# Sample attention interleaved with the prompt's attention pairs, the gate products moved behind both

### What does this kernel compute?

```python
h = x @ w_in                # q latent, kv latent, rope key, retention q k v gate, branch gates ga and gb
A = latent attention        # prompt: causal, 8 heads; sample: over the paged cache
B = retention, group norm, swish gate
x = LN1(alpha*x + (sigmoid(ga) * A @ w_attn_out + sigmoid(gb) * B @ w_ret_out) @ w_o)
x = LN2(alpha*x + ConvFFN(x))
# sample attention, per sample and head (absorbed form):
q_abs = q_nope @ w_uk;  s = (q_abs . c_past + q_rope . kr_past) * scale
o = (softmax(s) @ c_past) @ w_uv
```

### What was edited?

The eight samples are cut into ten units each (0 to 3 score, 4 to 8 weigh the sample before and finish the scores, 9 spreads the maximum), and each engine runs these 80 units in one fixed order between the steps of the attention pairs: 15 in the first pair, 20 in each of the others, five after them. The queries of all samples are made ahead of the pairs. The gates leave the pairs; their tiles now stand in line with the merge tiles (gate, merge, gate, merge for each pair of output tiles), and the tanh stays on the chip in place of the trip through DRAM. Since x's space holds the transposed pages meanwhile, x is reloaded from DRAM and split again during the last sample. The page buffers are 18 in place of 24, the gathers start after the last retention head, and several copies of the pairs move from VectorE to ScalarE. Scores and partial outputs of the samples share two PSUM banks.

```diff
-            return PGX[c][:] if b % 3 == 2 else PGC[:, b % 3, 4 * c:4 * c + 4, :]
+            return HOMES[(b * NCH + c) % NH_PG]
...
+        def units(p, at_):
+            if p == 0:
+                n, before = (0, 0, 1, 1, 1, 1, 2, 1, 2, 1, 2, 2, 1), 0
+            else:
+                n, before = (1, 2, 3, 1, 1, 2, 1, 2, 1, 2, 1, 2, 1), 15 + 20 * (p - 1)
+            before += sum(n[:at_])
+            return range(before, before + n[at_])
+        UNITS = 10
+        AFTER_PAIRS = range(75, UNITS * DEC)
...
+            sp.wait_ge(S["v_full"], 4)
+            sp.wait_ge(S["q_taken"], 8)
+            sp.dma_start(XT[:], xT_scr).then_inc(S["y_back"], 16)
             for jj in range(4):
-                for s in range(2):
-                    sp.dma_start(GG[:, jj, s, :, :], g_scr[s, jj * 2:jj * 2 + 2].rearrange("m p c -> p m c")
-                                 ).then_inc(S[f"gates_back{jj}"], 16)
...
+                for i, (off, w_m) in enumerate(((OFF_GB, w_ro), (OFF_GA, w_ao))):
+                    n = N_MIX + 4 * jj + 2 * i
+                    c0 = 2 * jj * P
+                    if n == N_MIX:
+                        sp.wait_ge(S["pv_chunk"], 48)
+                    cols_slot(n, w_in, off + c0, off + c0 + P)
...
+                    cols_slot(n + 1, w_m, c0, c0 + P, 4)
...
+            def gather(b, c):                                    # GpSimd
+                g = b * NCH + c
+                if g >= NH_PG:
+                    pool.wait_ge(S["pv_chunk"], g - NH_PG + 1)
+                if g >= 11:
+                    pool.sem_inc(S["go_on"])
+                    pool.wait_ge(S["page_turned"], g - 10)
+                chunk(b, c)
...
+            def sample_dve(j):                                   # VectorE
+                b, u = divmod(j, UNITS)
+                par, more = b % 2, b + 1 < DEC
+                if u == 0:
+                    turn_chunk(b, 7)
+                if u == 6 and b >= 2:
+                    latent_out(par, b - 2)
+                if u == 5 and b:
+                    inv_sum(1 - par)
+                if u == 7:
+                    scores_back(par, b)
+                if u == 9:
+                    max_rows(par)
+                if more and 2 <= u < 6:
+                    turn_chunk(b + 1, u - 2)
+                if more and u == 6:
+                    turn_rope(b + 1)
+                if more and u >= 7:
+                    turn_chunk(b + 1, u - 3)
+                if not more and 5 <= u < 9:
+                    x_again_lo(u - 5)
...
+            def sample_unit(j):                                  # TensorE
+                b, u = divmod(j, UNITS)
+                par = b % 2
+                if u == 0:
+                    pe.wait_ge(q_staged.sem, q_staged.after())
+                    if b >= 2:
+                        pe.wait_ge(o_parts.sem, o_parts.after())
+                    score_half(b, 0, range(5))
...
+                if u == 4:
+                    if b:
+                        sum_spread(1 - par)
+                    pe.wait_ge(parts.sem, parts.after())
+                    if b:
+                        weigh_chunk(b - 1, 0)
+                if u == 5:
+                    if b >= 2:
+                        latent_turn(b - 2)
+                    if b:
+                        weigh_chunk(b - 1, 1)
+                        weigh_chunk(b - 1, 2)
+                if u == 6:
...
+                    turn_parts(0)
+                    turn_parts(1)
+                    score_new(b)
+                if u == 7 and b:
+                    for c in range(3, 6):
                         weigh_chunk(b - 1, c)
...
+                if u == 8:
+                    max_turn(par)
+                    if b:
+                        for c in range(6, NCH):
+                            weigh_chunk(b - 1, c)
+                if u == 9:
+                    max_spread(par)
...
+                for s in range(2 * NT):                          # TensorE, steps of a pair
+                    now = units(p, 3 + s)
+                    turn_probs(s)
+                    for j in now[:1]:
+                        sample_unit(j)
+                    pe.wait_ge(probs_back.sem, probs_back.after())
+                    if s + 2 < 2 * NT:
+                        scores(s + 2)
+                    if s % 2:
+                        last = weigh(s // 2)
+                    for j in now[1:]:
+                        sample_unit(j)
...
+            for n in range(N_MIX, N_O, 2):
+                if n > N_MIX:
+                    for m in range(2):
+                        gate_tile(n, m)
                 for m in range(2):
-                    merge_tile(n, m)
+                    merge_tile(n + 1, m)
```

More of the change, by code:

```diff
@@ L268, in build @@
[L268 to L271, removed]
+        (QN, MR, TQ, UQ, UK), e2 = plan(
+            0, ("q_lat", [P, 3, COLS]), ("mla_rope", [P, COLS]), ("rope_tmp", [P, 2, COLS]), ("w_uq", [P, 3, 2, P]),
+            ("w_uk", [P, 2, P]))
@@ L354, in build @@
             sem(n)
[L355 to L359, removed]
+        s_pg = [sem(f"pages_landed{j}") for j in range(NH_PG)]
         S = sems
@@ L545, in _ @@
[L545 to L552, removed]
@@ L642, in _ @@
             pool.wait_ge(S["idx_ready"], 1)
-            pool.wait_ge(S["uk_T_ready"], 4)
-            for c in range(NCH):
-                if c:
-                    pool.wait_ge(S["probs_ready"], 6 * NT + c)
-                chunk(0, c)
-            attn_done = Count(S["attn_done"], start=1)
-            pool.wait_ge(attn_done.sem, attn_done.after(4))
-            pool.wait_ge(S["out_stored"], 16 * 7)
+            def gather(b, c):
[6 more added lines that the diff above has]
+                chunk(b, c)
+            pool.wait_ge(S["head_done"], RH)
+            for c in range(2, NCH):
+                gather(0, c)
+            pool.wait_ge(s_done, N_MIX)
+            for c in range(2):
+                gather(0, c)
+            pool.wait_ge(S["lat_normed"], 2)
             rope_page(0)
@@ new lines, in x_again_hi, with sample_act @@
+            def x_again_hi(q):
+                act.wait_ge(S["y_back"], 16)
+                k = slice(2 * q, 2 * q + 2)
+                nc.scalar.activation(X2H[:, k], XT[:, k], ACT.Copy).then_inc(S["x2_hi"], 1)
+            def sample_act(j):
+                b, u = divmod(j, UNITS)
+                if u == 0 and b:
+                    exp_sample((b - 1) % 2, 0)
+                if u == 1 and b:
+                    exp_sample((b - 1) % 2, 1)
+                if u == 3 and b + 1 < DEC:
+                    stage_query(b + 1)
+                if u == 4:
+                    parts_back()
+                if b == DEC - 1 and 5 <= u < 9:
+                    x_again_hi(u - 5)
+                if u == 9 and b:
+                    outputs_back(b - 1)
@@ new lines, in attn_pair @@
+            def attn_pair(p):
+                for j in units(p, 0):
+                    sample_act(j)
+                for hh in range(2):
+                    act.wait_ge(q_full.sem, q_full.after())
+                    nc.scalar.activation(two(QT[0:64, hh, :]), pair(2 + hh, 0, 64), ACT.Copy).then_inc(S["pair_copied"], 1)
+                act.wait_ge(k_full.sem, k_full.after())
+                for hh in range(2):
+                    last = nc.scalar.activation(two(KTB[0:64, hh, :]), pair(1, 64 * hh, 64 * hh + 64), ACT.Copy, scale=SCALE)
+                last.then_inc(S["pair_copied"], 1)
+                act.wait_ge(v_full.sem, v_full.after())
+                nc.scalar.activation(VB[0:META, 0, :], PS[0:META, 5, 0:P], ACT.Copy)
+                nc.scalar.activation(VB[:, 1:NT, :], PS[:, 4, :].rearrange("p (t c) -> p t c", t=4), ACT.Copy
+                                     ).then_inc(S["pair_copied"], 1)
+                if p == 0:
+                    spread_query()
+                    stage_query(0)
+                for j in units(p, 1):
+                    sample_act(j)
+                exps(0)
+                exps(1)
+                for j in units(p, 2):
+                    sample_act(j)
+                for s in range(2 * NT):
+                    now = units(p, 3 + s)
+                    probs_back(s)
+                    for j in now[:1]:
+                        sample_act(j)
+                    if s + 2 < 2 * NT:
+                        exps(s + 2)
+                    for j in now[1:]:
+                        sample_act(j)
+                act.wait_ge(S["at_full"], p + 1)
+                nc.scalar.activation(AT[:, p, DEC:T0], PS[:, 3, DEC:T0], ACT.Copy)
+                nc.scalar.activation(AT[:, p, T0:], PS[:, 2, :], ACT.Copy).then_inc(S["pair_copied"], 1)
+                if p == 0:
+                    act.wait_ge(S["tok_full"], 1)
+                    nc.scalar.activation(CTOK[:, 1:NT, :].rearrange("p (a b) c -> p a (b c)", a=2), PS[:, 4:6, :], ACT.Copy
+                                         ).then_inc(S["tok_out_ready"], 1)
@@ new lines, in _ @@
```

(293 more changed lines are left out.)

694 lines of the change are left out of this document (220 added, 474 removed).

### Where does the old version spend its time?

One profiled execution on the slowest core, in us unless ns is written; L12 is line 12 of the kernel. 1 busy time (PEld: TensorE's weight loads), 2 busy tenths in 40 slices (PEclk: granted clock), 3 DMA queues, 4 the chain that ended last, 5 costly groups with the idle time before them and its releaser, 6 DMA issues.

```text
span 1055.6 us, 22630 instructions
## 1 busy us (share of the span) xinstructions
PE 983.0 (93%) x9310; PEld 904.9 (86%) x9310; DVE 666.5 (63%) x1054; ACT 386.4 (37%) x857; POOL 69.1 (7%) x76
## 2 busy tenths in 40 slices
PE   4999999999999996777789999999999999999995
PEld 4999999987889884554468999999999999999995
DVE  7548654765655556666664649698764334777567
ACT  4323433324243342231232323366653113656331
POOL 0000000000000033344400000000000000000000
PEclk8999999999999998699999999999999999999998
DMA  8522456040405166787726673233233343232643
GB/s 249 164 71 74 103 144 151 13 121 21 122 21 147 40 195 220 249 267 268 262 62 224 199 201 86 78 92 109 79 99 90 90 115 85 81 102 67 180 115 130
DMA packets 179381, 136.89 MB, mean 130 GB/s; under 512 B 19219, under 2 KB 163448, under 8 KB 179032
## 3 DMA queue, kind: packets, MB, share of 16 engines
q1 hardware_dynamic: 166442, 93.47, 31.6%
q0 software_dynamic: 10368, 37.75, 10.7%
q10 hardware_dynamic: 2502, 4.68, 1.3%
HBM read 124.17 MB, written 11.80 MB: 129 GB/s over the span
## 4 chain that ended last, share of the span: by engine, by line
PE 76%; DVE 14%; issue 4%; another core or an unknown queue 2%; ACT 2%; DMA 1%; DVEq 0%; SPq 0%; ACTq 0%
PE PS L1990 33%; PE PS L2218 9%; PE PS L2667 8%; PE PS L2729 5%; PE PS L2001 3%; PE PS L2562 3%; PE PS L2390 3%; DVE w_lo L1202 2%; DVE pages_T L1461 2%; PE PS L2255 2%; PE PS L2445 1%; PE PS L2244 1%; PE PS L2232 1%; PE PS L2316 1%
## 5 line engine op out<-in xcount | busy, mean ns | idle before, releaser
L1990 PE MATMUL PS<-x_hi,w_hi 128*128 128x262 f32 (+1 forms) x744 | 163.4, 291 | 2.5 <-DVE x_lo L1249 1.4
L1202 DVE TENSOR_TENSOR w_lo<-w_raw,w_hi 128x2048 fp32r<-128x2048 f32 (+3 forms) x65 | 125.9, 1936 | 59.3 <-ACT w_hi L680 47.8
L1990 PE MATMUL PS<-x_lo,w_hi 128*128 128x262 f32 (+1 forms) x744 | 159.5, 286 | 0.0
L1990 PE MATMUL PS<-x_hi,w_lo 128*128 128x262 f32 (+1 forms) x744 | 159.2, 285 | 0.0
L680 ACT ACTIVATE w_hi<-w_raw 128x2048 fp32r<-128x2048 f32 (+3 forms) x59 | 94.5, 1601 | 146.0 <-PE PS L1990 88.3
L1990 PEld LDWEIGHTS PS<-x_hi,w_hi 128*128 128x128 f32 x744 | 120.1, 190 | 5.8 <-issue 2.1
L1990 PEld LDWEIGHTS PS<-x_lo,w_hi 128*128 128x128 f32 x744 | 119.6, 190 | 0.0
L1990 PEld LDWEIGHTS PS<-x_hi,w_lo 128*128 128x128 f32 x744 | 119.5, 190 | 0.0
L2218 PE MATMUL PS<-x_hi,w_hi 128*128 128x262 f32 (+1 forms) x256 | 78.7, 307 | 0.0
L631 POOL DMA_INDIRECT pages_c<-in_cache_kv_latent_dram,page_rows x48 | 46.4, 966 | 424.5 <-DVE w_uk_T L1508 372.0
L2218 PE MATMUL PS<-x_hi,w_lo 128*128 128x262 f32 (+1 forms) x256 | 73.5, 287 | 0.0
(11 more groups left out here) (380 smaller groups left out, 2300.1 us busy)
## 6 DMA issues: line engine op xcount, KB each, us to landing
w_raw<-in_w_ffn_in_dram SPq DMA_DIRECT2D x44, 512.0 KB, 4.7
w_raw<-in_w_in_dram SPq DMA_DIRECT2D x37, 512.0 KB, 7.0
w_raw<-in_w_ffn_out_dram SPq DMA_DIRECT2D x28, 320.0 KB, 3.8
w_raw<-in_w_o_dram SPq DMA_DIRECT2D x12, 512.0 KB, 6.3
w_raw<-in_w_ffn_out_dram SPq DMA_DIRECT2D x16, 384.0 KB, 4.0
gate_scratch<-gate_out ACTq DMA_DIRECT2D x8, 524.0 KB
gates<-gate_scratch SPq DMA_DIRECT2D x8, 524.0 KB, 8.9
x_T_scratch<-x_sum_T SPq DMA_DIRECT2D x1, 2144.0 KB, 7.5
```

The costliest lines, as they stand in the source:

```text
L1202: V.tensor_tensor(WL[:, par, 0:nk], RAW[:, par, 0:nk], WH[:, par, 0:nk].bitcast(F32), ALU.subtract).then_inc(s_wsplit, 1)
L1990: last = T.matmul(PS[:, bank, 0:n], w[:, par, k, m * P:(m + 1) * P], x[:, k0 + k, half * n:(half + 1) * n], start=start and k == 0 and w i ...
```

### How long did it take before?

| | |
|---|---|
| median of three runs | 1056.61 us |
| profiled execution, its time / its span | 1057.4 / 1055.6 us |
| TensorE busy (share of the span) | 983.0 us (93%) |
| VectorE busy | 666.5 us (63%) |
| ScalarE busy | 386.4 us (37%) |
| GpSimd busy | 69.1 us (7%) |
| DMA moved, mean rate | 136.89 MB, 130 GB/s |
| chain that ended last | PE 76%, DVE 14%, issue 4% |

### What did the forecast say?

TensorE's work at the dense pace was taken as the bound: 4 x 25 + 8 x 10.5 + 93 + 14 = 291 us in place of 342, 51 less; 31 us of waits, splitting and seams leave 20: 1037 us, 1012 to 1062.

### Faster or slower?

Slower: a run takes 10.5% more time than it did.

The changed kernel takes 1169.65 us (median of 10 runs, 1165.03 to 1175.12) against 1058.35 us before: 1.1055 times as long, 95% interval 1.1027 to 1.1083, 111 us slower. The profiled execution has a span of 1172.2 us.

What follows compares the result with a forecast made beforehand.

Steps and rivals of the forecast that it cites:

- 24 us that were charged for waits: Interleaved samples: 3 us per sample for page and engine waits; with 7 for extra splitting and seams, 31 us off the gain.
- A pair without gates is about 25 us: Attention pairs: TensorE is the limit of the 48.5 us, half of it gate products; without them about 25 us.
- The gates stand alone, 93 us: Dense part behind the attention: 768 gate matmuls at 121 ns, 93 us, now stand alone there.
- If each of the 80 units waits 0.75 us more, 1066 us: Sample units: such page or engine waits, 60 us, outweigh the 51 gained; slower by over 0.5%: chance 0.13.
- 2 x 10.5: Two samples in a pair: a sample's TensorE work at the dense pace is about 10.5 us, against 18.2 us before.
- The page rate no longer counts: Page transfers, 256 to 303 GB/s before: they start earlier and spread over the pairs, so their rate no longer counts.

### Why was the prediction wrong?

The forecast was 1037 us (1012 to 1062) and faster; the kernel takes 1169.65 us, 111 us slower than before. The main cause is that the change moves work that cost little where it stood. The gate products filled waits inside the attention pairs, and while they stood there TensorE ran at its full clock. Taken out, they lengthen the dense part behind the attention by 78 us, and a pair without them takes 50 us where it took 48.5 us with them. Interleaving the samples doesn't earn this back, and with 18 page buffers its own page waits eat most of what it gains. With the gates behind and the samples after the pairs, with 20 buffers, the kernel takes 1200.3 us, 142 us over the kernel before. Interleaving the samples brings it to 1102.2 us, 98 us back. Going from 20 buffers to the change's 18 adds 67.5 us: 1169.65.

From the forecast to the result it is 133 us. The page waits account for 43.5 of them if all 24 us that were charged for waits were meant for pages (67.5 less 24), and for 67.5 at most. The rest, 65 to 89 us, is there with 20 buffers too, where VectorE waits 3.5 us for pages in all.

- **"A pair without gates is about 25 us": the step that failed.** It subtracted the gates' 23 us of TensorE time from a pair of 48.5 us, because TensorE was busy throughout, and took what was left as the time that a pair adds. Run bare, with neither gates nor samples between its steps, a pair took 50 us. With three quarters of the gate products left out of the kernel before, the whole kernel fell by 12.7 us only (1060.7 to 1048.0), though some 70 us of matmul time were gone, and a pair still took 45 us. The pair is a chain: scores, maximum on VectorE, exponential on ScalarE, normalising, turning, weighing. About half of TensorE's busy time in it was filler. The other half, 21.5 us in the pair with gates, became 37.65 us in the bare pair, at a granted clock of 0.64 in place of 1.00, and for 12 us TensorE waited. So the sum left out two things: the waits that the gates had covered, and the slower products.

- **"The gates stand alone, 93 us".** Right: at the measured 122 ns a matmul, 768 of them are 94 us. The dense part grew from 51 to 129 us, less than by 94, mainly because 96 of these matmuls run before 594 us, among the last sample's work.

- **The 24 us charged for waits, 3 us per sample.** The mechanism was right, the size wrong by nearly three: 67.5 us. I had read that the third group of a sample's page chunks is asked for only when the sample before starts weighing, and that a transfer takes 4.2 us, but not that VectorE's wait also holds up the reciprocal TensorE needs for its next weighing, and so the next release. The loop is weighing, 0.8 us to the issue, 4.2 to 4.6 us to the landing, 1.25 us of transpose, weighing again, two or three times a sample. VectorE waited 105.7 us for pages; with 20 buffers 3.5 us, and the kernel was 67.5 us faster. With the weighing reading a resident matrix, so that no gather waits for it, it was 74 us faster, 1095.6 us. The Trainium skill (DMA: Bandwidth & Descriptors, Rules for kernel authors) says to issue a transfer early and to wait on it late; this trace agrees, with some 5 us exposed at each refill for two buffers too few.

- **18 buffers alone aren't the fault.** The kernel before, held to 18, took 1067.5 us, 11 us more. Not in the forecast: buffers and order have to be looked at together. In the program of the new units the weighing that frees a buffer stands in the unit whose transpose, or the next one's, needs it refilled; with 20 buffers it stands earlier. That this order makes the cap dear is argued from the program, since no run changed the order of the units alone.

- **"If each of the 80 units waits 0.75 us more, 1066 us".** With this the forecast allowed for a slower kernel. The kind of failure was right, the price too low. Almost without page waits a pair with two samples takes 68 us (20 buffers), where the sum had 25 + 2 x 10.5 = 46 us and 6 of waits.

- **"The page rate no longer counts".** Right: 109 GB/s over the stretch, 154 before. With 18 buffers it gained nothing, since the wait for each refill took its place.

Left open: how long a bare pair would take at the full clock, since no run has one; how much of the 68 us is the lower clock (0.85 in that stretch) and how much waits between engines; and of the 142 us, what the preparation ahead of the pairs and the copies moved to ScalarE cost each. These weren't tried apart.

### What carries over to other kernels?

Before work is moved out of a busy stretch, ask what that stretch takes without it: an engine busy for 100% can be carrying filler. Here filler that was taken out cost nearly its whole time elsewhere, while the chain that it had covered stayed as long. Leaving most of it out in place (here three quarters of the gates, for 12.7 us) measures that in one run. For a ring of buffers, write beside each refill the step that frees it and the step that needs it, and count the time between; here two buffers, 18 or 20, decided over 67.5 us.

### What did the runs show of the hardware?

The clock fell as the filler went. Pairs with gates ran at a granted clock of 1.00, that is 2.4 GHz throughout; bare pairs, with TensorE waiting in every step, at 0.60 to 0.64, so, as a mean of the two levels, most of the time at 1.2 GHz; pairs with the samples in between at 0.74 (18 buffers) and 0.85 (20); pairs with a quarter of the gates at 0.81 to 0.85. The Trainium skill (TensorE: Matmul & The Clock Gate, What's actually happening) says that the clock is passed at half rate when the engine has been idle; these rows agree. The pair's score matmul over 512 keys shows it. Before (a mean in ns follows the busy us):

```profile
L2229 PE MATMUL PS<-k_heads,q_heads 96*128 96x512 f32 x16 | 8.2, 591 | 0.0
```

after, in three of the pairs:

```profile
L2220 PE MATMUL PS<-k_heads,q_heads 96*128 96x512 f32 x12 | 9.6, 893 | 0.3 <-ACT probs_T L846 0.2
```

and with the units behind the pairs (18 buffers):

```profile
L2220 PE MATMUL PS<-k_heads,q_heads 96*128 96x512 f32 x16 | 16.6, 1141 | 9.4 <-ACT probs_T L846 9.4
```

591, 893 and 1141 ns for the same instruction: a busy time read from a trace holds only while the stretch around it stays as dense.
